# Ten idle matrix products, an early table load, a split first weight chunk and later exponentials at the start of a decoder block

### What does this kernel compute?

```python
h = rms_norm(x, norm_mix_g[l])                 # x * rsqrt(mean(x*x) + eps) * g
proj = h @ w_in[l]                             # [256, 1024] @ [1024, 7168]
xr = proj[..., 0:1024]                         # first input of the recurrent branch
...
y_rnn = rglru_branch(xr, gr, conv_w[l], conv_b[l], ..., lru_lambda[l])   # needs exp(-|lru_lambda|)
lam = exp(sum(q1 * k1)) - exp(sum(q2 * k2)) + lam_init
y_att = diff_attention(q, k, v, lam, lam_init, subln_g[l], rel_bias_table)
x = x + (gates[..., 0, :] * (y_rnn @ w_proj_rnn) + gates[..., 1, :] * (y_att @ w_proj_att)) @ w_out
x = x + moe_ffn(rms_norm(x, norm_ffn_g), ...)
return rms_norm(x, norm_final_g)
```

### What does the change do?

Ahead of its first transposition TensorE runs ten products of the identity with itself into a bank that is not read. ScalarE takes a root of one element of the identity before its first square. The first chunk is loaded by two transfers of 512 rows each, with a signal for each. The first two units run together: for the first 512 rows the products of both units, then for the other 512 rows. The turning of the small vectors and the bias vector follow behind both units, and ScalarE's two exponentials stand behind its eviction of the second unit.

```diff
...
+WARM = 10
...
@@ -292,8 +293,12 @@
                 if i >= 2:
                     eng.wait_ge(s["unit_done"], units_through(i - 2))
-                eng.dma_start(wst[:, i % 2], w[:, col:col + CH].rearrange("(k p) n -> p k n", p=P)
-                              ).then_inc(chunk_loaded[i % 2], 16)
+                src = w[:, col:col + CH].rearrange("(k p) n -> p k n", p=P)
+                if i == 0:
+                    eng.dma_start(wst[:, 0, 0:KC // 2, :], src[:, 0:KC // 2, :]).then_inc(s["first_half_loaded"], 16)
+                    eng.dma_start(wst[:, 0, KC // 2:KC, :], src[:, KC // 2:KC, :]).then_inc(chunk_loaded[0], 16)
+                else:
+                    eng.dma_start(wst[:, i % 2], src).then_inc(chunk_loaded[i % 2], 16)
             chunk(0)
             for r, a in ((V_CONVB, A["conv_b"]), (V_LAM, A["lru_lambda"])):
@@ -490,6 +495,8 @@
         @block.scalar
         def _(eng):
+            eng.wait_ge(s["identity_ready"], 2)
+            eng.activation(st[:, 0, 3:4], ident[:, 0:1], ACT.Sqrt)
             for t in range(TT):
                 eng.wait_ge(s[f"x_loaded_{t}"], 16)
                 eng.activation(tile(2 + t)[:, 0:4, :].rearrange("p a b -> p (a b)"), hn[:, t, :], ACT.Square,
@@ -504,10 +511,6 @@
                     eng.activation(hT[:, c, t * P:(t + 1) * P], bank[2 + 2 * t][:, c * P:(c + 1) * P],
                                    ACT.Copy, scale=gainT[:, c:c + 1]
                                    ).then_inc(s["norm_low_ready"], 1)
-            eng.wait_ge(s["softplus_in"], 1)
-            eng.activation(sp[:, 1, :], sp[:, 0, :], ACT.Exp, scale=-1.0).then_inc(s["softplus_exp"], 1)
-            eng.wait_ge(s["lambda_sums_ready"], 2)
-            eng.activation(lam[:, 2:4], lam[:, 0:2], ACT.Exp).then_inc(s["lambda_exps_ready"], 1)
             def unit_out(u):
@@ -533,6 +536,11 @@
             for u in range(unit("xr"), unit("v", 3) + 1):
                 unit_out(u)
+                if u == unit("xr", 1):
+                    eng.wait_ge(s["softplus_in"], 1)
+                    eng.activation(sp[:, 1, :], sp[:, 0, :], ACT.Exp, scale=-1.0).then_inc(s["softplus_exp"], 1)
+                    eng.wait_ge(s["lambda_sums_ready"], 2)
+                    eng.activation(lam[:, 2:4], lam[:, 0:2], ACT.Exp).then_inc(s["lambda_exps_ready"], 1)
             eng.wait_ge(s["vectors_ready"], 1)
             for n in range(KC):
@@ -1125,6 +1133,8 @@
         @block.tensor
         def _(eng):
             eng.wait_ge(s["identity_ready"], 2)
+            for _ in range(WARM):
+                eng.matmul(bank[6][:, 0:P], ident[:, :], ident[:, :], start=True, stop=True)
             eng.wait_ge(s["gain_loaded"], 16)
             eng.transpose(bank[7][:, 0:KC], gain[:, :], ident[0:KC, 0:KC]).then_inc(s["gain_turned"], 1)
             def turn(src, t, ready, turned):
@@ -1169,21 +1179,30 @@
                                          start=(k == 0), stop=(k == KC - 1))
                 ins.then_inc(s["unit_done"], 1)
-            for n in range(4):
-
-                product(unit("xr") + n, rhs=hT, ready=None if n else lambda k: (
-                    (s["norm_low_ready"], KC // 2 + k + 1) if k < KC // 2 else (s["norm_high_ready"], k + 1)))
-                if n == 0:
-
-                    eng.wait_ge(s["gain_ready"], 1)
-                    eng.wait_ge(s["vectors_loaded"], 16 * 7)
-                    eng.transpose(bank[7][:, 0:NV], pv[:, :], ident[0:NV, 0:NV]).then_inc(s["vectors_turned"], 1)
-
-                    eng.wait_ge(s["constants_ready"], 1)
-                    eng.wait_ge(s["rel_loaded"], 16)
-                    eng.wait_ge(s["onehot_loaded"], 16)
-                    eng.matmul(bank[6][0:H, 0:DIFFS], rel[:, :], onehot, start=True, stop=True
-                               ).then_inc(s["bias_vector_done"], 1)
+            for first in (0, KC // 2):
+                eng.wait_ge(chunk_loaded[0] if first else s["first_half_loaded"], 16)
+                for u in range(2):
+                    for n in range(2):
+                        for k in range(first, first + KC // 2):
+                            if u == n == 0:
+                                eng.wait_ge(s["norm_high_ready"] if first else s["norm_low_ready"],
+                                            k + 1 if first else KC // 2 + k + 1)
+                            f = 2 * u + n
+                            ins = eng.matmul(bank[u][:, n * T:(n + 1) * T], wst[:, 0, k, f * P:(f + 1) * P], hT[:, k, :],
+                                             start=(n == 0 and k == 0), stop=(k == KC - 1), skip_group_check=True)
+                    if first:
+                        ins.then_inc(s["unit_done"], 1)
+            eng.wait_ge(s["gain_ready"], 1)
+            eng.wait_ge(s["vectors_loaded"], 16 * 7)
+            eng.transpose(bank[7][:, 0:NV], pv[:, :], ident[0:NV, 0:NV]).then_inc(s["vectors_turned"], 1)
+
+            eng.wait_ge(s["constants_ready"], 1)
+            eng.wait_ge(s["rel_loaded"], 16)
+            eng.wait_ge(s["onehot_loaded"], 16)
+            eng.matmul(bank[6][0:H, 0:DIFFS], rel[:, :], onehot, start=True, stop=True
+                       ).then_inc(s["bias_vector_done"], 1)
+            for n in range(2, 4):
+                product(unit("xr") + n, rhs=hT)
             for n in range(4):
                 product(unit("v") + n, lhsT=hT)
```

More of the change, by code:

```diff
@@ L97, in bucket_onehot @@
     return out
-SIGNALS = """gain_loaded gain_turned gain_ready x_loaded_0 x_loaded_1 vectors_loaded
+SIGNALS = """gain_loaded gain_turned gain_ready x_loaded_0 x_loaded_1 first_half_loaded vectors_loaded
 block_diagonals_cleared block_diagonals_loaded onehot_loaded
```

### What did one profiled run look like?

One profiled execution on the slowest core, in us unless ns is written; L12 is line 12 of the kernel. 1 busy time (PEld: TensorE's weight loads), 2 busy tenths in 40 slices (PEclk: granted clock), 3 DMA queues, 4 the chain that ended last, 5 costly groups with the idle time before them and its releaser, 6 DMA issues.

```text
span 1257.9 us, 13466 instructions
## 1 busy us (share of the span) xinstructions
PE 1173.9 (93%) x5558; PEld 586.6 (47%) x5558; DVE 291.2 (23%) x601; ACT 179.8 (14%) x354; POOL 41.9 (3%) x35
## 2 busy tenths in 40 slices
PE   6999999999999999999998989898899898999986
PEld 5678888886643334333343324333333333333322
DVE  3402747261421220211211020102111111201012
ACT  3033333201200101001010001000010101010002
POOL 1000003800000000000000000000000000000000
PEclk9999999999999999999999999999999999999999
DMA  6645723766799999999999999999999999999994
GB/s 196 206 135 181 285 89 113 268 241 260 282 399 429 428 427 429 426 429 427 426 428 428 427 429 426 428 429 427 427 427 428 428 428 426 428 427 429 427 428 184
DMA packets 55672, 452.29 MB, mean 360 GB/s; under 512 B 7972, under 2 KB 9118, under 8 KB 31038
## 3 DMA queue, kind: packets, MB, share of 16 engines
q1 hardware_dynamic: 55614, 451.42, 87.0%
HBM read 450.35 MB, written 1.06 MB: 359 GB/s over the span
## 4 chain that ended last, share of the span: by engine, by line
PE 58%; DMA 38%; DVE 3%; ACT 1%; issue 0%; SPq 0%; DVEq 0%; ACTq 0%
PE bank L1375 24%; PE bank L1164 15%; DMA arena<-in_w_down_e 14%; DMA w_gate_sb<-in_w_down_e 10%; DMA w_up_sb<-in_w_down_e 7%; DMA w_down_sb<-in_w_down_e 7%; PE banks L1328 3%; PE banks L1375 3%; PE bank L1277 2%; PE bank L1168 2%; PE banks L1510 2%; PE bank L1510 2%; DVE arena L880 1%; DMA w_down_sb<-in_w_in 1%; PE banks L1198 0%
## 5 line engine op out<-in xcount | busy, mean ns | idle before, releaser
L1375 PE MATMUL bank<-arena 128*64 128x512 f32 x1024 | 231.9, 599 | 19.8 <-DMA arena<-in_w_up_e 5.6
L1164 PE MATMUL bank<-arena,w_down_sb 128*128 128x256 f32 x1024 | 225.6, 381 | 3.5 <-DMA w_down_sb<-in_w_in 2.3
L1164 PEld LDWEIGHTS bank<-arena,w_down_sb 128*128 128x128 f32 x1024 | 194.7, 191 | 31.6 <-DMA w_down_sb<-in_w_in 2.6
L1375 PEld LDWEIGHTS bank<-arena 128*64 128x64 f32 x1024 | 71.6, 137 | 161.9 <-issue 137.2
L1375 PE MATMUL bank<-w_gate_sb,arena 128*64 128x512 f32 x544 | 122.5, 596 | 11.5 <-DMA w_gate_sb<-in_w_down_e 4.7
L1375 PE MATMUL bank<-w_up_sb,arena 128*64 128x512 f32 x512 | 115.3, 596 | 9.1 <-DMA w_up_sb<-in_w_up_e 3.8
L1375 PE MATMUL bank<-w_down_sb,arena 128*64 128x512 f32 x480 | 108.1, 596 | 9.2 <-DMA w_down_sb<-in_w_up_e 3.8
L1056 DVE TENSOR_SCALAR arena<-bank 128x512 f32<-128x512 f32 x32 | 22.1, 692 | 247.7 <-PE bank L1375 246.6
L1375 PEld LDWEIGHTS bank<-w_gate_sb,arena 128*64 128x64 f32 x544 | 37.1, 137 | 87.1 <-issue 65.4
L967 DVE TENSOR_TENSOR arena<-banks,g2T 128x512 f32<-128x512 f32 (+1 forms) x32 | 21.9, 684 | 226.5 <-PE banks L1328 225.6
L1375 PEld LDWEIGHTS bank<-w_up_sb,arena 128*64 128x64 f32 x512 | 35.7, 137 | 80.0 <-issue 66.9
(11 more groups left out here) (274 smaller groups left out, 803.1 us busy)
## 6 DMA issues: line engine op xcount, KB each, us to landing
arena<-in_w_gate_e SPq DMA_DIRECT2D x26, 2048.0 KB, 44.0
arena<-in_w_up_e SPq DMA_DIRECT2D x26, 2048.0 KB, 42.8
arena<-in_w_down_e SPq DMA_DIRECT2D x24, 2048.0 KB, 41.9
w_down_sb<-in_w_in SPq DMA_DIRECT2D x14, 2048.0 KB, 8.2
w_gate_sb<-in_w_gate_e SPq DMA_DIRECT2D x14, 2048.0 KB, 44.0
w_up_sb<-in_w_up_e SPq DMA_DIRECT2D x14, 2048.0 KB, 44.5
w_down_sb<-in_w_down_e SPq DMA_DIRECT2D x14, 2048.0 KB, 41.8
w_gate_sb<-in_w_down_e SPq DMA_DIRECT2D x14, 2048.0 KB, 41.2
```

The source lines that it names most:

```text
L1164: ins = eng.matmul(ps[:, n * T:(n + 1) * T], w[:, k, (2 * b + n) * P:(2 * b + n + 1) * P], rhs[:, k, :], start=(k == 0), stop=(k == KC - 1))
L1375: ins = eng.matmul(ps[b * JB:(b + 1) * JB, :], lhsT, w[:, h * CH:(h + 1) * CH], **flags)
```

### How fast was the old version?

| | before |
|---|---|
| median of three runs | 1256.85 us |
| the profiled execution, its own time | 1259.6 us |
| its span in the trace | 1257.9 us |
| TensorE products, weight loads | 1173.9 us (93%), 586.6 us (47%) |
| VectorE, ScalarE, GpSimd | 291.2, 179.8, 41.9 us |
| chain that ended last | TensorE 58%, DMA 38%, VectorE 3%, ScalarE 1% |
| bytes moved, mean rate | 452.29 MB, 360 GB/s |

### What was expected?

TensorE and its feeders bound the kernel to about 603 us, then the experts' weight transfers; 3.4 us from an earlier start and 1.4 us from the clock sum to 4.8 us, giving 1252.1 us, range 1250.2 to 1254.8.

### What happened to the run time?

Change in run time: -0.17%.

Twelve runs of each kernel gave a median of 1256.72 us after the change (1254.94 to 1258.26) and 1258.94 us before (1256.13 to 1261.33). The ratio is 0.9983, with a 95% interval of 0.9975 to 0.9990: the change gains 2.2 us, with an interval of about 1.3 to 3.1 us (0.0010 and 0.0025 of 1258.94 us). The three runs of before that were known ahead, with a median of 1256.85 us, are the three lowest of these twelve. The traced execution of the changed kernel took 1256.93 us itself, with a span of 1255.2 us.

What follows compares the result with a forecast made beforehand.

Steps and rivals of the forecast that it cites:

- The second half of the chunk: First two units: due near 14 us, not waited for, since 16 calls on the first half of the rows take 6.9 us.
- ScalarE was free in time for the third unit: Behind the first two units: the exponentials wait, but ScalarE is free before the third unit must be evicted; no size given.
- The strongest rival: First two units: idle products leave the clock at half, 6.9 us more each, about 1267 us; chance of slower 0.04.
- both rows of x then come out normalised about 1.0 us earlier, the turns end near 10.4 us: At the front: the 1.28 us table load leaves the path to the root; a product can start near 10.2 to 10.5 us.
- the clock: First unit: with idle products first and no gap between turns and products, the clock rises sooner, winning 1.4 of 1.9 us.
- the start of the products: At the front: with the table load off the path and the chunk in two, the first products start 3.4 us earlier.
- a stream of weights that swallows the gain: Experts' weight transfers: the milder rival, in which they absorb the gain, leaving 1256.5 us; chance of within 0.2% was 0.14.
- the front is passed on: From front to end: time saved at the front moves the whole weight stream, so nearly all of 4.8 us reaches the end.

Runs made afterwards that it cites:

- filled gap: The changed kernel with seven more idle products behind the turning of the gain, so TensorE works until the turns of x start; 1255.64 us, ratio 0.9979.

### Why the prediction missed the size

The prediction was 1252.1 us with a range of 1250.2 to 1254.8, from 1256.85 us before and a gain of 4.8 us. Measured were 1256.72 us and a gain of 2.2 us, between about 1.3 and 3.1.

**The main cause of the gain: with the chunk in two parts the first products follow the turns of x (its transpositions on TensorE) at once and no longer wait for the whole chunk.** With the chunk whole TensorE waited for it after its turns in every trace: 2.33 and 0.70 us in two traces of the kernel before, where the chunk landed at 13.71 and 12.31 us, and 1.56 us with the idle products and the early root added. In the changed kernel the first half landed near 9.6 us, there was no such wait, and the chain has the products from 11.05 us on, in place of 13.75 and 12.35. The units of v, the fifth and those behind it, started 3.6 us earlier than in the first trace of before and 2.7 us earlier than in the second. Of this the earlier start of the products is 2.7 and 1.3 us; the rest, 0.9 and 1.4 us, comes from the clock in the first two units. So against the second trace the clock gave as much as the start, and whether the change brings that part, or only the execution, is not shown.

The times show that the split is needed, not that it is enough. With the idle products and the early root alone the time was 1259.15 us, a ratio of 1.0004 (0.9994 to 1.0013) to before. With the chunk in two parts, its two units run together and the later exponentials, but no idle products and no early root, it was 1257.83 us, a ratio of 0.9991 (0.9982 to 1.0001); the whole change gave 0.9983 (0.9975 to 0.9990). How much the idle products add once the chunk is split lies within these intervals and is open.

Two more steps of the forecast held. The second half of the chunk, expected near 14 us, landed near 12.8 us and was not waited for. ScalarE was free in time for the third unit: the 64 records (two for each product call) of the first two units and the next 64 run without a wait in the chain. The strongest rival, that the idle products leave the clock at half through both first units, did not come: the 64 records took 14.87 us, and at half the rate of later products they would take about 27.9.

**Failed: "both rows of x then come out normalised about 1.0 us earlier, the turns end near 10.4 us".** The forecast took the table load of 1.28 us off the path ahead of the norm's square root on ScalarE, and let everything behind the root move with it. The load did leave the path, and the root ran 1.03 us earlier (5.64 against 6.67 us). But that moved VectorE's scaling of the first row tile under GpSimd's clear of 128 x 3072 elements, and it took 1.83 us in place of 0.82. The turns started at 7.96 us, as before at 7.97, and ended at 11.05 us; the first product started at 10.84 us, where 10.2 to 10.5 was forecast. In all seven traces in which the clear began near 4.7 us the scaling ended 0.53 to 0.55 us after it, whether it had begun at 5.99 or at 7.14 us, so an earlier root had nothing to win while the clear stood there. With the clear held back until both tiles were scaled, the scaling took 0.75 us and the turns started at 6.88 us; the whole kernel took 1255.22 us, a ratio of 0.9975 (0.9966 to 0.9985) to before. The Trainium skill says, in "SBUF — State Buffer", section "Who interferes with whom", that a VectorE operation in a two-port mode, which a tensor_scalar can enter, contends with a GpSimd operation, and that the one issued first holds the shared ports for its whole length while the other is blocked. The traces agree in direction: the scaling began at 6.07 us, while the clear that began at 4.71 us was running, and it ended 0.53 us after the clear. That is less than the 0.75 us that it takes alone, so the recorded times show a little less than a full wait.

**Mis-sized: the clock.** The first unit of the kernel before ran in part at the lower clock and lost 1.9 us against later products of its kind; the forecast counted on winning back 1.4 us of it. In the trace of the changed kernel the 64 records of the first two units took 14.87 us; at the rate of 20.92 us for 96 they would take 13.95, so 0.9 us were still lost and about 1.0 us won. This term changes from execution to execution: two executions of the kernel before took 8.86 and 9.37 us for the same first unit, and with the clear held back, with the split alone and with a filled gap the 64 records took about 14 us. The Trainium skill says, in "TensorE: Matmul & The Clock Gate", section "What's actually happening", that the number of products run at the lower clock varies from run to run; the 8.86 and 9.37 us agree.

**Mis-sized: the start and the time before, because one trace and three runs stood for all.** The forecast moved the start of the products by 3.4 us, from a landing of the chunk at 13.71 us that it took as the kernel's own. In the second trace of before, with the landing at 12.31 us, the units of v started at 43.44 us in place of 44.33. In the same way 1256.85 us, the median of three runs, stood for a kernel whose twelve runs have a median of 1258.94; that accounts for 2.1 of the 4.6 us between the forecast and the measured time. It is by chance, too, that the measured 1256.72 us lies beside the 1256.5 us that the forecast gave for a stream of weights that swallows the gain: against the twelve runs of before the gain is there.

**Right as far as the first wait for expert weights: the front is passed on.** In both kernels the way from the start of the units of v to that wait takes 565.5 us (it begins at 609.83 us in the chain of before, not near 603 us as the forecast read it). With 100 more idle products at the front everything started 19.23 us later, and the median rose by 18.97 us.

**Open.** Of the 3.6 us in the first pair of traces 2.6 us were left at the last expert product. From the first wait for expert weights to that product, three traces with the chunk whole took 631.25, 631.62 and 631.70 us, and four with the chunk in two took 631.97 to 633.23 us (a fifth has no wait in its chain at that point). No run tells whether this is spread of the transfers or a cost of about 1 us that the change brings. With 100 more idle products it was 632.53 us, 0.3 us more than in the changed kernel, so a front that ends 19.23 us later makes little difference to it.

### What carries over to other kernels?

Where the first products wait for their weights, load these in the parts in which the products use them, and order the products so that the first part gives enough work to cover the second. When an operation is moved earlier on one engine, look in the timeline at what runs on the others at that time: here a clear that could wait 3.7 us without delaying the kernel took back the whole microsecond that an earlier table load had won. Where the gain hangs on a landing time or a clock in the first 20 us, read it from more than one execution before summing it.

### What did the runs show of the hardware?

The record of the granted clock can be wrong at the start of a trace. In the second trace of the kernel before it shows 1.00 throughout:

```profile
14.00:15.00 1.00, 1.00 (x3) 0.80 (x3) 0.00 (x0) 0.00 (x0) 0.00 (x0) 1.00 1.06 397
...
18.00:19.00 1.00, 1.00 (x7) 0.87 (x6) 0.00 (x0) 0.00 (x0) 0.00 (x0) 1.00 1.33 217
```

Yet three or four records fall into a microsecond until 17 us, as at a recorded 0.50 in the first trace, and six or seven after it; the first 32 records took 9.37 us, where later ones take 6.97. The counts tell the clock where the record does not.

The clock can also fall far behind the front. In the kernel with the split alone, busy time by stretch:

```profile
325.00:329.00 4.00, 2.76 (x22) 2.35 (x20) 2.57 (x12) 1.30 (x2) 0.00 (x0) 1.00 1.02 434
329.00:333.00 4.00, 3.88 (x11) 1.10 (x12) 0.44 (x2) 0.00 (x0) 0.00 (x0) 0.57 1.00 430
```

TensorE had been busy for 2.76 of 4 us during the routing, and the next eight products took 3.61 us, where the changed kernel needed 1.94 us for the same eight: 1.66 us that this execution lost. Of the eight traces one more, that with the filled gap, lost as much in this stretch; the other six did not. The changed kernel, with 3.08 of 4.3 us busy in the same stretch, kept its upper clock, so these rows do not tell what made the clock fall.
